# Half of the late weight loads of a hybrid layer issued from ScalarE's DMA queue

**Trace summary.** The page is one execution under the profiler, slowest core; times in us unless marked ns, Lnnn a source line. Parts: engine busy times, 40 slices in busy tenths (PEclk is TensorE's granted clock), DMA queues, the critical chain, the costliest instruction groups (busy, mean ns, idle before and its releaser), DMA issues.

```text
span 173.9 us, 2207 instructions; the slowest of 8 cores (172.1 to 173.9 us)
## 1 busy us (share of the span) xinstructions
PE 147.4 (85%) x870; PEld 87.9 (51%) x870; DVE 47.8 (28%) x94; ACT 44.2 (25%) x74; POOL 28.2 (16%) x50
## 2 busy tenths in 40 slices
PE   0699999999999999759999999999825989765780
PEld 0558888888883356548644333333201356432440
DVE  1565345553423836874031000000000310000011
ACT  2535522455247054594011000000001311100020
POOL 2424233099912000010200100000000000000001
PEclk9999999999999999996999999999997899999999
DMA  5899999999999999999999999999999999999402
GB/s 137 222 332 304 354 332 285 283 309 314 277 322 345 329 344 352 334 342 330 329 324 347 321 345 355 323 355 334 345 340 331 350 325 339 332 329 330 182 8 60
DMA packets 13123, 52.81 MB, mean 304 GB/s; under 512 B 2049, under 2 KB 2614, under 8 KB 11064
## 3 DMA queue, kind: packets, MB, share of 16 engines
q1 hardware_dynamic: 12796, 52.50, 91.9%
q10 hardware_dynamic: 316, 0.17, 0.3%
HBM read 52.39 MB, written 0.27 MB: 303 GB/s over the span
## 4 chain that ended last, share of the span: by engine, by line
PE 46%; issue 44%; ACT 3%; DMA 2%; DVE 2%; POOLq 0%; POOL 0%; SPq 0%
PE ps L683 9%; PE ps L685 8%; PE ps L684 8%; PE ps L745 4%; PE ps L844 4%; DMA land<-in_w_in 2%; PE ps L828 2%; PE ps L890 1%; PE ps L697 1%; PE ps L777 1%; PE ps L700 1%; PE ps L854 1%; DVE bias L574 1%; ACT L464 1%; PE ps L884 1%
## 5 line engine op out<-in xcount | busy, mean ns | idle before, releaser
L890 PE MATMUL ps<-land,h 128*64 128x512 f32 (+1 forms) x192 | 40.4, 578 | 6.0 <-DMA land<-in_w_up 6.0
L890 PEld LDWEIGHTS ps<-land,h 128*64 128x64 f32 x192 | 14.3, 141 | 31.1 <-issue 29.5
L934 PE MATMUL ps<-land,bias 128*64 128x256 f32 x176 | 21.0, 384 | 6.8 <-DMA land<-in_w_down 6.1
L934 PEld LDWEIGHTS ps<-land,bias 128*64 128x64 f32 x176 | 12.0, 136 | 15.0 <-DMA land<-in_w_down 7.1
L662 DVE SCALAR_TENSOR_TENSOR v<-ps,small,kT 128x512 f32<-128x512 f32 (+1 forms) x3 | 2.1, 707 | 42.1 <-PE ps L890 42.1
L486 ACT ACTIVATE kT<-ps,small 128x512 f32<-128x512 f32 (+1 forms) x3 | 2.0, 652 | 45.1 <-PE ps L890 45.1
L683 PE MATMUL ps<-w_hi,h 128*128 128x512 f32 x32 | 12.6, 393 | 0.0
L387 POOL TENSOR_TENSOR small<-small 128x1 f32<-128x1 f32 x1 | 0.5, 537 | 73.4 <-DVE small L673 73.4
L684 PE MATMUL ps<-w_lo,h 128*128 128x512 f32 x32 | 12.5, 389 | 0.0
L685 PE MATMUL ps<-w_hi,h 128*128 128x512 f32 x32 | 12.5, 389 | 0.0
L520 DVE TENSOR_TENSOR w_lo<-land,w_hi 128x1024 fp32r<-128x1024 f32 (+1 forms) x9 | 10.2, 1130 | 3.2 <-ACT w_hi L417 1.8
(11 more groups left out here) (142 smaller groups left out, 185.9 us busy)
## 6 DMA issues: line engine op xcount, KB each, us to landing
land<-in_w_gate SPq DMA_DIRECT2D x8, 1408.0 KB, 21.1
land<-in_w_up SPq DMA_DIRECT2D x8, 1408.0 KB, 21.2
land<-in_w_down SPq DMA_DIRECT2D x11, 1024.0 KB, 22.8
land<-in_w_in SPq DMA_DIRECT2D x19, 512.0 KB, 11.9
land<-in_w_out SPq DMA_DIRECT2D x8, 512.0 KB, 17.4
land<-in_xT SPq DMA_DIRECT2D x8, 256.0 KB, 9.6
land<-in_w_in SPq DMA_DIRECT2D x2, 256.0 KB, 4.5
near<-rel_by_distance SPq DMA_DIRECT2D x4, 96.0 KB, 10.6
```

The lines of the kernel that those rows point to most:

```text
L890: last = pe.matmul(ps[s * OWN:(s + 1) * OWN, bank + j, 0:n], h2[:, k % 4, k // 4, :], raw(kind, k)[:, s * HALF_FF + c0:s * HALF_FF + c0 + ...
L934: last = pe.matmul(ps[n * OWN:(n + 1) * OWN, OUT_BANK[q], 0:256], actT[:, c, s * OWN:(s + 1) * OWN], raw("d", c)[:, at:at + 256], start=Fa ...
```

**Starting point.**

- median of 3 runs: 174.67 us (174.41 to 175.5)
- the profiled execution: 175.64 us, span 173.9 us on its slowest core
- spans of the 8 cores: 172.1 to 173.9 us
- TensorE busy: 147.4 us (85%)
- VectorE, ScalarE, GpSimd busy: 47.8, 44.2, 28.2 us
- read from HBM by a core: 52.39 MB, 303 GB/s over the span
- SyncE's DMA queue: 52.50 MB, 91.9% of 16 engines' span

**Computes.**

```python
def reference(x, ...):
    h = rms_norm(x, norm_mix[l])
    proj = h @ w_in[l]
    q, k, v, u, z = jnp.split(proj, [...], axis=-1)
    y_b = moba_attention(q, k, v, rel_bias)
    y_a = chunked_gmlp(u, z, ...)
    y = jnp.concatenate([rms_norm(y_b, out_norm_b[l]), rms_norm(y_a, out_norm_a[l])], axis=-1)
    x = x + y @ w_out[l]
    h = rms_norm(x, norm_ffn[l])
    x = x + (jax.nn.silu(h @ w_gate[l]) * (h @ w_up[l])) @ w_down[l]
    return rms_norm(x, norm_final)
```

**Modification.** From up of tile 2 on, the four loads of w_up (tiles 2, 6, 3, 7) and the odd tiles of w_down (1, 3, 5, 7, 9) are issued by ScalarE, in one loop that stands behind its square of x2 and ahead of its silu. Each waits for the same count of `w_used` as before. SyncE leaves them out and issues the others. Sources, places, semaphores of landing and the order of TensorE are unchanged.

```diff
--- before.py
+++ after.py
@@ -60,6 +60,9 @@
 
 
 LANDED = 48
+
+
+ON_ACT = [("up", 2), ("up", 6), ("up", 3), ("up", 7), ("d", 1), ("d", 3), ("d", 5), ("d", 7), ("d", 9)]
 
 
 OUT_BANK = [7, 3]
@@ -250,28 +253,30 @@
                 eng.wait_ge(h_hi, k)
 
 
+        def source(kind, i):
+            if kind == "x":
+                return t["xT"][P * i:P * (i + 1), :]
+            if kind == "kv":
+                return t["w_in"][P * i:P * (i + 1), HALF:3 * HALF]
+            if kind == "q":
+                return t["w_in"][2 * P * i:2 * P * (i + 1), 0:HALF].rearrange("(k p) n -> p k n", p=P)
+            if kind == "uz":
+                return t["w_in"][P * i:P * (i + 1), 3 * HALF:5 * HALF]
+            if kind == "a":
+                return t["w_out"][HALF + P * i:HALF + P * (i + 1), :]
+            if kind == "b":
+                return t["w_out"][P * i:P * (i + 1), :]
+            if kind == "g":
+                return t["w_gate"][P * i:P * (i + 1), :]
+            if kind == "up":
+                return t["w_up"][P * i:P * (i + 1), :]
+            return t["w_down"].rearrange("(s r) n -> r s n", s=2)[P * i:P * (i + 1), :, :]
+
         @block.sync
         def _(sp):
-            def source(kind, i):
-                if kind == "x":
-                    return t["xT"][P * i:P * (i + 1), :]
-                if kind == "kv":
-                    return t["w_in"][P * i:P * (i + 1), HALF:3 * HALF]
-                if kind == "q":
-                    return t["w_in"][2 * P * i:2 * P * (i + 1), 0:HALF].rearrange("(k p) n -> p k n", p=P)
-                if kind == "uz":
-                    return t["w_in"][P * i:P * (i + 1), 3 * HALF:5 * HALF]
-                if kind == "a":
-                    return t["w_out"][HALF + P * i:HALF + P * (i + 1), :]
-                if kind == "b":
-                    return t["w_out"][P * i:P * (i + 1), :]
-                if kind == "g":
-                    return t["w_gate"][P * i:P * (i + 1), :]
-                if kind == "up":
-                    return t["w_up"][P * i:P * (i + 1), :]
-                return t["w_down"].rearrange("(s r) n -> r s n", s=2)[P * i:P * (i + 1), :, :]
-
             for r, (kind, i, _) in enumerate(LOADS):
+                if (kind, i) in ON_ACT:
+                    continue
                 if W_BEFORE[r]:
                     sp.wait_ge(w_used, W_BEFORE[r])
                 if X_BEFORE[r]:
@@ -479,6 +484,14 @@
                     .then_inc(final_ready, 1)
             a.wait_ge(x2_ready, 1)
             a.activation(out_row[:, :], x2[:, :], ACT.Square, accum_out=ss_2).then_inc(ss_2_ready, 1)
+
+            for kind, i in ON_ACT:
+                r = LOAD_OF[kind, i]
+                a.wait_ge(w_used, W_BEFORE[r])
+                place = raw(kind, i)
+                if kind == "d":
+                    place = place.rearrange("p (k n) -> p k n", k=2)
+                a.dma_start(place, source(kind, i)).then_inc(landed[r % LANDED], 16)
 
             for j, (c0, n) in enumerate(CHUNKS):
                 a.wait_ge(gate_done, j + 1)
```

**Predicted.** Bound by loads where the change acts, at 340 to 348 GB/s and DMA share 1.00; 174.7 us plus about 2.2 for TensorE's later end, with the 5.5 us tail unchanged, gave 176.9 us, range 174.6 to 179.5.

**After the run.** The edit cost 1.1% of the run time.

The changed kernel takes 177.49 us (median) against 174.75 us for the kernel before beside it. The ratio is 1.0108, with a 95% interval of 1.0066 to 1.0151: slower clear of the noise, though whether by more than 1% is not settled. The medians are over all runs, while the ratios are of fast runs alone (two of the six of the changed kernel were in the chip's slower state), so a ratio is not the quotient of two medians; by the ratio the loss is about 1.9 us. In a later session, where the kernel before takes 178.06 us, the same kernel was again at 1.0114 (1.0058 to 1.0169).

What follows compares the result with a forecast made beforehand.

Steps and rivals of the forecast that it cites:

- No byte removed, bandwidth unchanged: Gate and up loads: the change removes no byte and only moves the order of arrival; loads ran at 340 to 348 GB/s.
- Equal shares of the two queues: Loads from about 92 us: with equal shares ScalarE's queue, 32 us of work against 42, runs ahead; up(7) lands near 126.
- The last gate tile, gate(7), at 136 to 140 us and a down projection 3 to 7 us late: End of gate and up: gate(7) lands at 136 to 140 us, not 128; down projection starts 3 to 7 us late, mostly slack.
- the length of SyncE's queue at 92 us: At ScalarE's first new load, about 92 us, SyncE's queue still holds some 11 us of gate and up.
- Last byte not later, even tiles last, two tiles of work per landing: End of w_down: last byte near 166.5 us; even tiles last, 3.1 us apart, each with two tiles of 1.95 us to multiply.
- The 1 to 3 us put on it: End of the down projection: TensorE ends 1 to 3 us behind the 168.4 us of the kernel before.
- Issues on ScalarE cost nothing: ScalarE's issue time for the moved loads lies in its idle stretch and costs nothing.
- The rival, better fed engines: Two queues feed the 16 engines better; last byte 2 us earlier, time 172.6 us; faster by over 1% given 0.07.

**Why the prediction was right, and where it missed.**

**The outcome.** Forecast was a loss of about 2.2 us, to 176.9 us, because the even tiles of w_down come last and TensorE ends 1 to 3 us later. The kernel took 177.49 against 174.75 us, 1.0108 times the time before (1.0066 to 1.0151), which is about 1.9 us. The direction and the place were foreseen; the size came out right in part by luck: by the forecast's own figures the order of the tiles is worth about 1 us, and the granted clock, which added to it, stands in no term of the sum.

**The main cause** is work of TensorE left behind late, paired landings at the very end of w_down. Before, the 11 tiles came in the order of need, and TensorE had one tile of 1.95 us to do behind the last release. After, tile 9 (ScalarE's queue) is there before tile 8 (SyncE's), TensorE waits 2.9 to 3.1 us for tile 8 on the slowest cores and has tiles 8, 9 and 10 in front of it: 48 matmuls, 5.40 us at full clock. From the last byte to the end of the down projection it was 2.3 to 2.4 us on every core before, and 2.3 to 6.3 us after (mean 4.2; in the later session 3.8). Putting tile 9 alone back on SyncE's queue, with nothing else changed, took the kernel from 1.0108 and 1.0114 (two other sessions) to 1.0009 (0.9987 to 1.0030) times the kernel before, and the stretch behind the last byte back to 2.3 to 2.4 us on all 8 cores. Leaving out half of TensorE's work on tiles 8 to 10, with all loads in place, took the changed kernel from 179.82 to 177.75 us. The last byte landed no later than with the old order: at 166.7 against 166.8 us in that session (mean of the cores).

**No byte removed, bandwidth unchanged: right.** 346 and 349 GB/s after, 348 and 340 before, both at a DMA share of 1.00.

**Equal shares of the two queues: right for this change, and only by its sizes.** Gate and up shared as 170 and 177 GB/s, for packets of one size. With only the odd tiles of w_down moved, w_down against gate and up, the shares were 99 and 239 GB/s, at 313 and 288 packets. The two queues got like numbers of packets (of 11264 bytes for a row of gate or up, 4096 for one of w_down), not of bytes. Reckoned with equal shares of bytes, the last pair of gate and up would have been complete there at 144 to 148 us; it was 138.7 on the slowest core. The Trainium skill (DMA: Bandwidth & Descriptors, Queues, rings and completion order) says that a DMA engine goes round its queues at packet granularity, and the trace agrees as far as the counts go: 288 and 313 packets in 13 us. A packet of that page is several descriptors and one of the profile is one row, so the single turns are not seen here.

**The last gate tile, gate(7), at 136 to 140 us and a down projection 3 to 7 us late: wrong.** TensorE was released for the last pair at 129.6 us on the slowest core, and the down projection began at 137.55 us, 2.8 us earlier than on the slowest core before (140.39 us); on the mean of the cores it began at 138.3 against 138.7 us. The step that failed is the length of SyncE's queue at 92 us, put at 11 us from the median time to landing. By the packets of before, gate(5) was in at 91 us, up(5) at 95 and gate(2) at 99.7: 8 us. ScalarE's first load, issued at 91.4 us on the slowest core, also moved its first packet only at 95.1 us (92.3 and 96.3 us on core 0), so SyncE's queue had the engines to itself for some 4 us more, and ScalarE's finished up(7) near 129 us, not 126. So both queues were through with gate and up together, and the order was lost by little there. It did not change the sum, since TensorE waits for the loads anyway behind that point.

**Last byte not later, even tiles last, two tiles of work per landing: right. The 1 to 3 us put on it: not worked out.** The pairs stand in the timeline, 3.67 us each. The end has three tiles and not two, as tile 10 lands within the work on tiles 8 and 9. But tile 10 has no odd partner: with 3.9 us of work at tile 8 and tile 10 landing 3.1 us behind it, the prediction's own figures give an end 0.8 us later than before, and not the middle of 1 to 3. The traces give an estimate of 1.0 us: 5.40 us at full clock from the release of tile 8 to the end, against 4.42 us from the release of tile 9 before. In the first pair of profiles the last byte even landed 1.6 us earlier (163.4 against 165.0 us, mean of the cores).

**What the prediction left out** is the granted clock, and in both profiles the slowest core is one where it fell within the last tiles. The pairs leave waits of 2.5 to 3 us, and behind them the clock fell to half (1.2 of 2.4 GHz) on some cores. In the first profile core 3 did the last 48 matmuls in 8.32 us and core 7 in 5.40. In the later profile of the same kernel the slowest core needed 6.87 us for them, so 1.5 us of its end stand beside a clock of 0.52. On the 6 of the 16 cores of the two profiles that did them in 5.40 us TensorE ended 2.3 to 3.4 us behind the last byte, hardly more than the 2.3 us of before; on the slowest core of each it was 6.3 and 4.9 us. A dip costs time there because work, and no longer a landing, stands last: with tile 9 put back, dips ahead of the last two tiles were taken up by the waits. Over all executions of the later session the mean span of the 8 cores rose by 1.3 us (175.0 to 176.3), and that of the slowest core, which is the metric, by 1.8 us (176.3 to 178.1). A kernel with TensorE kept busy in the waits had 5.40 us on all 8 cores, but was about 4.5 us slower by the filler itself. How the loss divides between the three tiles of work and the clock, over all executions, stays open.

**Issues on ScalarE cost nothing: right.** The last was over at 127.3 us on the slowest core, silu began at 131.3 us.

**The rival, better fed engines, did not win.** It had the last byte 2 us earlier and the time at 172.6 us. In the first pair of profiles the last byte did land 1.6 us earlier, and the DMA share from 160 to 165 us fell from 0.58 to 0.25, but TensorE did not keep up. In the later session it was at 166.7 and 166.8 us, so two queues as such do not bring it. The profile before was also of a longer execution (175.64 us) than the median of its kernel (174.75); what made the last byte early in the one profile is open.

**Not explained:** with only up moved, w_down in order, the kernel is still 0.4% (0.1 to 0.7%) slower than before. The mean of the cores is level there (175.3 us both), and the slowest core is 0.7 us longer.

**What to carry to other kernels.**

Where a stream of loads already filled the DMA engines (a share of 1.00), a second queue gave no rate here; it only reordered arrivals, and the engine that takes tiles in a fixed order paid at the end of the stream. If two queues are wanted, let the last few tiles come from one of them, in the order of need, so that only one tile of work is left behind the last landing. Compare what each queue delivers by packets: the loads with the longer rows took the larger share here.

**What the runs showed of the hardware beyond what was expected.**

- Two queues shared by the number of packets: 244 and 95 GB/s at 284 and 300 packets on core 0 for rows of 11264 and 4096 bytes (121 to 134 us, only odd tiles of w_down moved), 170 and 173 GB/s at 406 and 399 for equal rows (100 to 126 us, the changed kernel).
- With three waits of 2 to 3.5 us between pairs of tiles, the granted clock fell to half on some cores and not on others of one execution. The Trainium skill (TensorE: Matmul & The Clock Gate, What's actually happening) has an idle engine go back to 1.2 GHz; the windows with 0.52 and 0.57 behind such waits agree. Not every such wait was followed by a dip: core 1 of the later profile had waits of 2.50, 3.15 and 2.71 us, and its last 48 matmuls took 5.40 us.
- Leaving out half of TensorE's work in the last three tiles of the kernel before brought the clock down for the rest of the kernel: 8 matmuls took 1.97 us instead of 1.08, on all 8 cores at tile 10. Less work was not less time.
- Cores can hold a granted clock of 0.81, neither of the two levels, while others of the same die are at 1.00: cores 0 and 1 in the first profile from 87 us on, cores 4 and 5 from 135 us on. A pair of tiles of w_down takes 4.43 us there instead of 3.67.
